# The last expert's rows kept on chip between an expert layer and the odd projections, and a router on column quarters

### What does this kernel compute?

```python
x = x + mix
x = x + ec_moe(rmsnorm(x, norm_ffn[i]), moe_w_router[i], ...)   # i = 0, 1
...
def ec_moe(h, w_router, w_gate, w_up, w_down):
    logits = jnp.einsum('bsd,de->bse', h, w_router).astype(jnp.float32)
    aff = jax.nn.softmax(logits, axis=-1)
    gates, idx = lax.top_k(aff.transpose(0, 2, 1), cap)          # 128 rows per expert
    xs = jax.vmap(lambda hb, ib: hb[ib])(h, idx)
    g = jnp.einsum('becd,edf->becf', xs, w_gate)
    u = jnp.einsum('becd,edf->becf', xs, w_up)
    y = jnp.einsum('becf,efd->becd', jax.nn.silu(g) * u, w_down) * gates[..., None]
    return scatter_add(idx, y)
...
h = rmsnorm(x, norm_mix[1])       # after the first expert layer
proj = h @ w_in                   # odd layer: columns 0:416 (low ranks), then 768 more with v
```

### Which lines change?

The last expert of the first expert layer no longer adds its rows in device memory. ScalarE and VectorE leave them, gated, as a high and a low part in a ring slot, and VectorE makes a 0/1 matrix `tokens` (expert row by token) by comparing token numbers with the expert's rows. SyncE loads `x_rows` into `oN` once the 15th expert's rows are added. `norm_stage` ahead of the odd layer is gone: `odd_gemm_stage` adds the last expert's rows to each tile by a product with `tokens`, stores the tile, squares, norms and turns it and splits it straight from PSUM, tile by tile between the low-rank products. The second wide weight is loaded after all row sums are done, and the split of it stands inside the loop of wide products.

The router of both expert layers now has 32 padded columns and writes the products of contraction steps `k` to four quarters of the PSUM partitions (`k % 4`); the quarters are added by the 0/1 product that also turns the logits. The low part of the second ring slot is made after the choice instead of before it.

```diff
+        rows, (tokens, mark, y_high, y_low) = m["oN"], last_rows(m, slots[2])
+        gain, ssx = st.sb("gain", [P, D]), st.sb("ssx", [P, NT])
+        row_junk = buf[:, slots[3], NT * LOW - D:NT * LOW]
...
+        TH, R = TP[:, :, :].rearrange("p a (k n) -> p (a k) n", n=P), CT
...
-            for s_ in range(2):
+            def load_w(s_):
...
+
+            sp.dma_start(gain[:], m["norm_mix_2_1"]).then_inc(gain_in, 16)
+            for t in range(NT):
+                sp.wait_ge(added, t + 1)
+                sp.dma_start(m["x1"][t * P:(t + 1) * P, :], rows[:, t, :]).then_inc(x_stored[t], 16)
+                if t == 0:
+                    load_w(0)
                     for t_, src in params:
                         sp.dma_start(t_[:], src).then_inc(par_in, 16)
+            sp.wait_ge(summed, 2 * NT)
+            load_w(1)
+            for t in range(NT):
+                sp.wait_ge(x_stored[t], 16)
...
-            pe.wait_ge(w_split, 1)
-            for t in range(NT):
-                if t % 2 == 0:
-                    pe.wait_ge(h_split, t // 2 + 1)
-                tile(t, 0, t).then_inc(low_done, 1)
+            def add_rows(t):
+                if t >= 1:
+                    pe.wait_ge(added, t)
+                for half in range(2):
+                    cols = slice(half * HALF, (half + 1) * HALF)
+                    for j, y_ in enumerate((y_high, y_low)):
+                        ins = pe.matmul(R[:, half, :], tokens[:, t * P:(t + 1) * P], y_[:, cols], start=j == 0, stop=j == 1)
+                    ins.then_inc(summed, 1)
+
+            def turn_h(t):
+                pe.wait_ge(h_ready, t + 1)
+                if t >= 1:
+                    pe.wait_ge(h_split, t)
+                for k in range(KD):
+                    ins = pe.transpose(TH[:, k, :], rows[:, t, k * P:(k + 1) * P], m["ident"][:])
+                ins.then_inc(h_turned, 1)
+
+            for t in range(NT + 2):
+                if t < NT:
+                    add_rows(t)
+                if 1 <= t <= NT:
+                    turn_h(t - 1)
+                if t == 2:
+                    pe.wait_ge(w_split, 1)
+                if t >= 2:
+                    pe.wait_ge(h_split, t - 1)
+                    tile(t - 2, 0, t - 2).then_inc(low_done, 1)
             for n in range(N + 1):
                 if n < N:
                     s_, t = divmod(n, NT)
...
         def _(act):
-            def cast_h(q):
-                toks = slice(q * 2 * P, (q + 1) * 2 * P)
-                act.activation(h_high[:, :, toks], m["hT"][:, :, toks], ACT.Copy).then_inc(h_cast, 1)
+            def square(t):
+                act.wait_ge(added, t + 1)
+                if t:
+                    act.wait_ge(squared, t)
+                act.activation(row_junk, rows[:, t, :], ACT.Square, accum_out=ssx[:, t:t + 1]).then_inc(squared, 1)
+
+            def take_root(t):
+                act.wait_ge(mean_in, t + 1)
+                act.activation(ssx[:, t:t + 1], ssx[:, t:t + 1], ACT.Sqrt).then_inc(x_root, 1)
+
+            def cast_h(t):
+                act.wait_ge(h_turned, t + 1)
+                act.activation(h_high[:, :, t * P:(t + 1) * P], TH, ACT.Copy).then_inc(h_cast, 1)
...
 
-            cast_h(0)
-            cast_w(0)
-            for q in range(1, 4):
-                cast_h(q)
-            cast_w(1)
             def low_root(t):
                 act.wait_ge(lroot_in, t + 1)
                 act.activation(ssl[:, :, t:t + 1], ssl[:, :, t:t + 1], ACT.Sqrt).then_inc(lroot, 1)
 
-            for t in range(NT):
+            def low_take(t):
                 act.wait_ge(low_done, t + 1)
+                act.wait_ge(squared, NT if t + 3 >= NT else t + 3)
                 act.activation(low[:, t, :], A[:, t % 4, 0:LOW], ACT.Copy)
                 if t:
                     act.wait_ge(low_sq, t)
...
                    .then_inc(low_sq, 1)
                 if t:
                     low_root(t - 1)
+
+            cast_w(0)
+            for t in range(NT + 3):
+                if t < NT:
+                    square(t)
+                if 1 <= t <= NT:
+                    take_root(t - 1)
+                if 2 <= t < NT + 2:
+                    cast_h(t - 2)
+                if t == 4:
+                    cast_w(1)
+                if t >= 3:
+                    low_take(t - 3)
             m["ring"].release(act)
-            cast_w(2)
             low_root(NT - 1)
             for n in range(N + 1):
                 if n < N:
                                    ACT.Copy).then_inc(y_in, 1)
+                if n == 3:
+                    cast_w(2)
                 if n == MLA_AT:
                     act.wait_ge(mla_in, 12 * 16)
                     act.wait_ge(ct_done, 3)
...
 
-            def low_h(q):
-                toks = slice(q * 2 * P, (q + 1) * 2 * P)
-                dve.wait_ge(h_cast, q + 1)
-                dve.tensor_tensor(h_low[:, :, toks], m["hT"][:, :, toks], h_high[:, :, toks].bitcast(F32), ALU.subtract)\
-                   .then_inc(h_split, 1)
+            def add(t):
+                dve.wait_ge(m["rows_in"][t], 16)
+                for half in range(2):
+                    cols = slice(half * HALF, (half + 1) * HALF)
+                    dve.wait_ge(summed, 2 * t + half + 1)
+                    ins = dve.tensor_tensor(rows[:, t, cols], rows[:, t, cols], R[:, half, :], ALU.add)
+                ins.then_inc(added, 1)
+
+            def norm(t):
+                one = ssx[:, t:t + 1]
+                dve.wait_ge(squared, t + 1)
+                dve.tensor_scalar(one, one, 1.0 / D, EPS, ALU.mult, ALU.add).then_inc(mean_in, 1)
+                dve.wait_ge(x_root, t + 1)
+                step(dve.reciprocal(one, one))
+                dve.wait_ge(x_stored[t], 16)
+                dve.scalar_tensor_tensor(rows[:, t, :], rows[:, t, :], one, gain[:], ALU.mult, ALU.mult).then_inc(h_ready, 1)
...
 
-            low_h(0)
-            low_w(0)
-            for q in range(1, 4):
-                low_h(q)
...
 
-            for t in range(NT - 1):
-                low_norm(t)
-            low_w(2)
-            low_norm(NT - 1)
+            dve.wait_ge(gain_in, 16)
+            for t in range(NT + 4):
+                if t < NT:
+                    add(t)
+                if 1 <= t <= NT:
+                    norm(t - 1)
+                if t == 1:
+                    low_w(0)
+                if 2 <= t < NT + 2:
+                    low_h(t - 2)
+                if t == 5:
+                    low_w(1)
+                if t == NT + 1:
+                    make_tables()
+                if t >= 4:
+                    low_norm(t - 4)
             c3, s3 = (v[:, :].rearrange("p (t c) -> p t c", c=16) for v in (cos, sin))
             o = QR + KR
             rope(step, dve, low[:, :, o:o + 16], low[:, :, o + 16:o + 32], c3, s3,
                 dve.tensor_tensor(v, turned, s2.unsqueeze(2).to_broadcast([P, HEADS, 64]), ALU.mult).then_inc(x_ready, 1)
+                if n == 4:
+                    low_w(2)
                 if n == MLA_AT:
                     dve.wait_ge(mla_cast, 1)
                     dve.tensor_tensor(w_mla_low, w_mla, w_mla_high.bitcast(F32), ALU.subtract)
...
-def moe_stage(nc, m, layer):
+def last_rows(m, slot):
+
+    of, of_r = m["ring"].buf[:, slot, :], m["ring"].buf_r[:, slot, :]
+    return of_r[:, 0:S], of[:, 3 * D:3 * D + 1], of_r[:, S:S + D], of_r[:, S + D:S + 2 * D]
+
+
+def moe_stage(nc, m, layer, keep_last):
 
 
...
         def _(sp):
             sp.dma_start(wr[:].rearrange("p k n -> p (k n)"), (m["w_router_0"], m["w_router_1"])[layer]).then_inc(wr_in, 16)
+            if keep_last:
+                sp.dma_start(token_ids[:], m["alibi"][0, 0:1, 896:896 + S].to_broadcast([P, S])).then_inc(ids_in, 16)
             m["ring"].feed(sp)
+            if keep_last:
+                sp.wait_ge(added, 16 * LAST)
+                for t in range(NT):
+                    if t % 4 == 0:
+                        sp.wait_ge((g_done, u_done)[t // 4], NE)
+                    sp.dma_start(m["oN"][:, t, :], m["x1"][t * P:(t + 1) * P, :]).then_inc(m["rows_in"][t], 16)
 
         @block.gpsimd
         def _(pool):
...
-            for e in range(NE):
+            for e in range(LAST if keep_last else NE):
...
         @block.tensor
         def _(pe):
-            pe.wait_ge(wr_in, 16)
+            pe.wait_ge(wr_ready, 1)
             for half in range(2):
                 for k in range(KD):
-                    ins = pe.matmul(U[0:NE, half, :], wr[:, k, :], m["hT"][:, k, half * HALF:(half + 1) * HALF],
-                                    start=k == 0, stop=k == KD - 1)
+                    j = slice(32 * (k % 4), 32 * (k % 4) + 32)
+                    ins = pe.matmul(U[j, half, :], wr_wide[:, k, :], m["hT"][:, k, half * HALF:(half + 1) * HALF],
+                                    start=k < 4, stop=k >= 4)
                 ins.then_inc(logits, 1)
             for t in range(NT):
                 if t % 4 == 0:
```

(84 more changed lines are left out.)

### What did one profiled run look like?

One profiled execution on the slowest core, in us unless ns is written; L12 is line 12 of the kernel. 1 busy time (PEld: TensorE's weight loads), 2 busy tenths in 40 slices (PEclk: granted clock), 3 DMA queues, 4 the chain that ended last, 5 costly groups with the idle time before them and its releaser, 6 DMA issues. The chain is left out here.

```text
span 4263.0 us, 58099 instructions
## 1 busy us (share of the span) xinstructions
PE 3737.7 (88%) x23144; PEld 3031.5 (71%) x23144; DVE 2453.0 (58%) x3883; ACT 1630.3 (38%) x2297; POOL 330.7 (8%) x207
## 2 busy tenths in 40 slices
PE   6988999989898999999798998599687998984996
PEld 3666778768777888887698776477586776773774
DVE  6267764139765555566332653777644666636775
ACT  2223332138431000002112762377524666623775
POOL 0001111000000000000000000043100000000441
PEclk9998999989999999999899999799898999997998
DMA  7201122331441111112223314499714103042997
GB/s 285 70 25 52 54 70 85 104 127 39 136 151 74 49 49 39 59 39 84 77 75 99 99 58 169 161 369 364 231 34 131 36 7 127 23 144 95 371 363 280
DMA packets 191119, 522.85 MB, mean 123 GB/s; under 512 B 27008, under 2 KB 126112, under 8 KB 172848
## 3 DMA queue, kind: packets, MB, share of 16 engines
q1 hardware_dynamic: 171280, 458.29, 29.7%
q0 software_dynamic: 16496, 59.36, 4.7%
q10 hardware_dynamic: 3120, 2.10, 0.2%
HBM read 432.00 MB, written 87.70 MB: 122 GB/s over the span
## 5 line engine op out<-in xcount | busy, mean ns | idle before, releaser
L2374 ACT ACTIVATE mlp_relu<-mlp_z 128x512 f32<-128x512 f32 x64 | 38.3, 598 | 616.2 <-PE mlp_z L157 616.2
L3471 DVE TENSOR_TENSOR ring_r<-ring,oN_r 128x4096 fp32r<-128x4096 f32 x48 | 212.2, 4423 | 73.0 <-ACT oN_r L3402 73.0
L155 PE MATMUL scans_G<-ring_r 128*128 128x512 f32 x544 | 221.6, 407 | 32.3 <-ACT scans_stg L2921 18.3
L3471 DVE TENSOR_TENSOR ring_r<-ring,hT_r 128x4096 fp32r<-128x4096 f32 x48 | 212.3, 4423 | 54.5 <-ACT hT_r L3402 54.5
L3402 ACT ACTIVATE oN_r<-ring 128x4096 fp32r<-128x4096 f32 x48 | 174.0, 3629 | 86.5 <-DMA ring<-in_w_all 74.8
L155 PE MATMUL mlp_z<-oN_r,mlp_w_high_r 128*128 128x512 f32 x512 | 200.3, 391 | 5.6 <-DVE ring_r L2415 5.6
L156 PE MATMUL mlp_z<-hT_r,mlp_w_high_r 128*128 128x512 f32 x512 | 200.0, 391 | 0.0
L157 PE MATMUL mlp_z<-oN_r,ring_r 128*128 128x512 f32 x512 | 199.9, 390 | 0.0
L155 PE MATMUL mlp_y_ps<-mlp_w_high_r,ring_r 128*128 128x512 f32 x512 | 199.6, 390 | 0.0
L157 PE MATMUL mlp_y_ps<-mlp_w_high_r,ring_r 128*128 128x512 f32 x512 | 199.2, 389 | 0.0
L156 PE MATMUL mlp_y_ps<-ring_r 128*128 128x512 f32 x512 | 199.2, 389 | 0.0
(11 more groups left out here) (656 smaller groups left out, 10180.1 us busy)
## 6 DMA issues: line engine op xcount, KB each, us to landing
ring<-in_w_all SPq DMA_DIRECT2D x118, 2048.0 KB, 10.6
ring<-in_w_mlp SPq DMA_DIRECT2D x16, 2048.0 KB, 8.4
ring<-in_w_all SPq DMA_DIRECT2D x12, 1024.0 KB, 6.3
branch_gates<-scans_stg SPq DMA_DIRECT2D x48, 256.0 KB, 2.0
merge_raw<-branch_gates SPq DMA_DIRECT2D x16, 768.0 KB, 5.1
ring<-in_w_even SPq DMA_DIRECT2D x4, 1536.0 KB, 6.6
qk_turned<-even_gemm_y SPq DMA_DIRECT2D x48, 128.0 KB, 1.9
ring<-qk_turned SPq DMA_DIRECT2D x6, 1024.0 KB, 4.9
```

Of the source, the lines that this page charges most:

```text
L155: pe.matmul(out, lh, rh, start=start, stop=False)
L2374: act.activation(r[:, n % 2, :], Z[:, n % 4, :], ACT.Relu).then_inc(z_free, 1)
L3471: dve.tensor_tensor(buf_r[:, b, :], buf[:, b, :], w_high[n % RING].bitcast(F32), ALU.subtract)\
```

### How fast was the old version?

| what | value |
|---|---|
| median of 3 runs | 4271.1 us (4269.61 to 4274.83) |
| profiled execution | 4264.88 us, span 4263.0 us |
| TensorE busy | 3737.7 us, 88% |
| VectorE busy | 2453.0 us, 58% |
| ScalarE busy | 1630.3 us, 38% |
| GpSimd busy | 330.7 us, 8% |
| 3037.00 to 3047.00 us: TensorE, VectorE, ScalarE busy | 0.00, 0.00, 0.33 us |
| 3047.00 to 3075.00 us (norm): TensorE, VectorE, ScalarE busy | 12.04, 16.62, 15.41 us |
| 3075.00 to 3084.00 us (splits): TensorE, VectorE, ScalarE busy | 0.18, 6.20, 8.72 us |
| 3084.00 to 3122.00 us (low-rank products): TensorE busy, granted clock | 38.00 us, 0.96 |
| 3122.00 to 3137.00 us: TensorE busy, granted clock | 10.22 us, 0.93 |

### What happened to the run time?

Run time stayed within half a per cent, up by 0.35%.

The kernel after takes 4284.91 us (median of 9 runs, 4278.65 to 4286.91) against 4270.82 us before (9 runs, 4259.68 to 4275.8). The ratio is 1.0035, with a 95% interval of 1.0026 to 1.0044: by the medians 14.1 us slower.

A forecast was written before the change was run, and what follows sets the result against it. Where the change acts, the prediction saw no throughput bound but two chains of waits: last expert to low-rank products, and the router. 4271 + 28 lost - 14 won gave about 4285 us, range 4264 to 4305.

The forecast's parts named there:

- The turn: Odd low-rank products: a serial chain of about 12 us a tile, where before had 4.5, plus 2 us a turn.
- The start of the loop: Odd projections: the gain queues behind 4 MB of rows, so the first add again comes near 3052 us.
- What came back: Behind the low-rank products: weight split 2 moving out of the way gives back most of a 4.78 us stall.
- The loop in all: Last expert to end of low-rank products: low products end near 3155, 33 us later; net about 28 us lost.
- The router: Both expert layers: 16.50 us of products before the selection may overlap on four column groups; 7 us a layer, 14 won.
- The sum: Whole kernel: 4271 + 28 - 14, about 4285 us, range 4264 to 4305.
- The way to the other side: Full router overlap wins 11 us a layer and the loop keeps its clock, losing only 15 us: about 4262 us.

The follow-up runs named there:

- the kernel with the shorter gaps: The changed kernel with the next tile's 0/1 product issued ahead of the low-rank product on TensorE, nothing else moved; 4256.07 us, ratio to before 0.9957.

### Why the prediction came out near the result, and where its steps missed

**The main cause.** The change makes the kernel 14.1 us slower because the odd projections became a serial loop: TensorE is given the next tile's 0/1 product only after the low-rank product of the tile two earlier, and each engine keeps its program order. So add and square of the new tile, root and scaling of the tile before it, the low part of the tile two earlier and then the transposes run one behind the other while no product is left to do. The trace shows turns of 13.1 to 14.0 us with 5.0 to 5.1 us of TensorE idle in each, where before a low-rank tile took 4.5 us. Moving that one 0/1 product ahead of the low-rank product, and nothing else, gave turns of 7.0 to 10.3 us and a time of 4256.07 us, 28.8 us less than the changed kernel and 14.2 us less than before (the new router without the kept rows is worth 7.7 us of that).

**The turn.** I had forecast about 12 us of chain and 2 us for slow products after the gap. It measured 13.1 to 14.0 us. The 2 us can be read in the rows: transposes of 1.94 instead of 1.06 us, and products that start 1.04 us apart, three of them, instead of 0.57 us until the clock is back. The granted clock was 0.80 over the loop, between 0.50 (1.2 GHz) in the 18 us before it, when TensorE was busy for 6.6 us, and 1.00 (2.4 GHz) in the 15 us behind it, when it was busy throughout. What I told wrong is whose steps these are: I had the chain as that of one tile, and it runs through three, held together by the program order of the engines and not by the data of one tile.

**The start of the loop.** I put the first add near 3052 us, behind a gain (the norm's weights) that queues behind 4 MB of rows, and it came at 3046.99. The reason held: the gain landed 14.8 us after the first of the rows was asked for, and the add waited for it. With the last expert's rows kept but the router of before, the first add stands at 3049.95, so about 2 us of the miss are a shorter wait, and 3 us come from the expert layer, which with the new router ended 3.3 us sooner in that execution. With the router of before, ScalarE's first square of the norm stands at 3051.28, against 3051.17 in the kernel before: the rows were asked for 12 us earlier there, and it won nothing, because the gain came last. In the changed kernel the first tile's rows were in by about 3042.4 at the latest (asked for at 3032.20, and no load of rows took over 10.2 us), so the gain alone held the add for some 4 us or more; no run loads the gain first. The last low-rank tile, which I put near 3155, was taken at 3148.6, and at 3154.1 with the router of before.

**What came back.** I expected most of a 4.78 us stall of TensorE behind the low-rank products to go, with a weight split that moved into the loop of wide products. Most of it went: the changed kernel's lag was 26.7 us at the last low-rank tile and 22.4 us at the first turned one.

**The loop in all.** I forecast 28 us lost. With the last expert's rows kept and the router of before the kernel took 4295.53 us, 25.3 us more than before, 16 to 30 us by the interval, which holds the 28.

**The router, the term that was mis-sized.** Of the 16.50 us of products ahead of the choice I said that I take half, but took 7 us a layer (half is 8.25), 14 us in all. With the router alone the kernel took 4262.54 us, 7.7 us less than before (4 to 12). The products shrank more than I took, to 6.12 us, and in the changed kernel the choice stood 9.7 us earlier after the first router product, but the first gather only 5.9 us earlier. What I left out is VectorE's subtraction for the second ring slot's low part. Before, it was done under the long products: both subtractions ended by 2655.8, the products at 2661.6. In the change it stands behind the choice, runs 4.42 us, and GpSimd's one-column operation, which the first gather waits for, took 4.38 instead of 0.19 us beside it. With the low part put back ahead of the choice that operation was back at 0.19 us, but VectorE reached the choice later, and the gather came only 1 us earlier. I priced a shorter stage by its own rows, and not by what ran under it and what the next stage waits for first.

That is not all of it. With the router alone the first gathers of the two layers came 6.7 and 5.0 us earlier, 11.7 us together, and the kernel gained 7.7 us. In its profiled execution the first layer's stretch from the first gather to ScalarE's last rows took 336.3 us against 330.2 us before. In the other four kernels the same stretch took 327.9 to 335.1 us, so single executions differ by several us here, and whether the new router has a part in it is open.

The Trainium skill, "TensorEngine Tiling (Array Packing)", Theoretical Speedup, gives up to 4 times for a dimension of at most 32; this trace shows 16.50 / 6.12 = 2.7 times, at a lower mean clock after than before.

The Trainium skill, "SBUF — State Buffer", SBUF: two separate sides, describes a port pair that VectorE and GpSimd lock for a whole instruction; the 4.38 us of a one-column operation beside a 4.42 us subtraction of two SBUF inputs, which started 0.09 us ahead of it and ended 0.05 us ahead of it, agrees with it.

**The sum.** 28 lost and 14 won gave 14, and 14.1 was measured. That these agree so closely is in part luck: 25.3 and 7.7 are what the parts measured alone, so I had the loss about 3 us too large, which is within its interval, and the gain about 6 us too large, which is not, and the two errors partly offset each other. The parts add up to 17.6 us, which the intervals allow. The way to the other side that I named, a loop that loses only 15 us and a router that wins 22, did not come; its sum is 4264 us and not the 4262 I gave. What stays open is the last few microseconds of the profiled executions: from the first gather to the last scatter the second expert layer took 329.6 us before and 333.6 us after, and 329.9 to 331.7 us in the four other kernels. No run was made to tell whether the change has a part in it; the first layer's spread of 327.9 to 336.3 us is wider than this difference.

### What carries over to other kernels?

In a loop where three engines hand a tile round, write down for one turn which instruction releases which, across the engines' program orders; if the chain contains the long product, the turn is a sum and not a maximum. Give TensorE, which here did its products in program order, the short product that starts the next tile's chain ahead of the long one. And a stage made shorter is worth what the next stage's first wait gains, so look at what stands right behind it and at the work that had been done under it.

### What did the runs show that was not expected?

- A one-column operation of GpSimd took 4.38 to 4.39 us beside VectorE's 128x4096 subtraction, and 0.19 us without it.
- Products on four column groups overlapped: 32 matmul records in 6.12 us instead of 16.50 us, the shorter time at the lower clock.
- After about 5 us of idle TensorE the transposes of a tile took 1.94 us instead of 1.06, so a gap in the chain cost some 2 us beyond itself; in the kernel with the shorter gaps the granted clock over the low products was 0.91 instead of 0.80.
